# Layer norms: two row tiles in one VectorE operation from the third tile on, the scale vector in ScalarE's activations

## The chip, the cores and the metric

The kernel runs on one core of a Trainium2 chip. The metric is the device time of one execution in microseconds, as the median of several runs.

## The reference, cut to what matters

Two stacks of blocks run one after the other on 256 tokens of width 1024, in float32. The change lies in the second stack, four layers deep, whose layers hold two layer norms each, eight in all.

```python
def layer_norm(x, g, b):
    xf = x.astype(jnp.float32)
    mu = jnp.mean(xf, -1, keepdims=True)
    var = jnp.mean(jnp.square(xf - mu), -1, keepdims=True)
    return ((xf - mu) * lax.rsqrt(var + LN_EPS) * g + b).astype(x.dtype)

for i in range(DEPTH_2):                       # 4 layers
    h = mixer(x)                               # gla, mla or conv
    x = layer_norm(ALPHA * x + h, ln_g[i, 0], ln_b[i, 0])
    x = layer_norm(ALPHA * x + sq_relu_mlp(x, mlp_w1[i], mlp_w2[i]), ln_g[i, 1], ln_b[i, 1])
    x = x + jax.nn.sigmoid(x @ ple_w_gate[i]) * (p[i] @ ple_w_proj[i])
```

## The kernel before

The state is kept with the 1024 features on partitions, as eight row tiles of 128 x 256 (features x tokens). Every product is made of three matmuls of halves: each operand is cut into a rounded high half and a low half that holds the rest, and high x high, low x high and high x low are summed. ScalarE makes high halves (`w_hi`, `a_hi`) and VectorE low halves (`w_lo`, `a_lo`); weights arrive in slots of 1024 rows x 256 columns and are cut two slots ahead. `product_norm` is the second product of a mixer or MLP with the layer norm behind it: the sums for mean and variance come from matmuls with ones, mean and inverse root are spread to all partitions in PSUM banks, and then each of the eight row tiles in `z` is centred, scaled, and written by ScalarE twice, as `a_hi` and as the new state `xt`, after which VectorE makes `a_lo`. The product that follows (`w1` of the MLP or the gate of `ple`) takes the row tiles k = 0 to 7 in order; for each it waits for `done[k]`, and does six matmuls (three for each of two output tiles).

Of the kernel before, what the change touches and what calls it, by code (L numbers as in the profile page):

```python
# [22 lines left out]
F32 = mybir.dt.float32  # L23
F32R = mybir.dt.float32r
I32 = mybir.dt.int32
ALU = mybir.AluOpType
ACT = mybir.ActivationFunctionType
AX = mybir.AxisListType

P = 128  # L30
D = 1024
DK = D // P
T = 256
# [180 lines left out]
def build(nc, A, out, upto=99):  # L214

    with ExitStack() as ctx:
        def sb(name, shape, dt=F32, scope=ctx):
            return scope.enter_context(nc.sbuf_tensor(name, shape, dt))
# [10 lines left out]
        xt = sb("xt", [P, DK, TT])  # L229
        a_hi = sb("a_hi", [P, DK, TT], F32R)  # L230
        a_lo = sb("a_lo", [P, DK, TT], F32R)
# [23 lines left out]
        with ExitStack() as h:  # L255
            h_hi = sb("h_hi", [P, 16, TT], F32R, h)
            h_lo = sb("h_lo", [P, 16, TT], F32R, h)
            z = sb("z", [P, DK, TT], F32, h)
# [10 lines left out]
        with ExitStack() as h:  # L269
# [3 lines left out]
            bias = sb("bias", [P, 2, NA_HEADS, T], F32, h)  # L273
# [73 lines left out]
        def walk(who, e):  # L347

            S = Signals(sems)
            pe, act, dve, pool, sp = (who == x for x in ("pe", "act", "dve", "pool", "sp"))  # L350
# [437 lines left out]
            def halves_of(x):  # L788
                return x.rearrange("p (h t) -> p h t", h=2)

            def in_halves(pair):
                return banks[:, pair[0]:pair[1] + 1:pair[1] - pair[0], 0:T // 2]
# [84 lines left out]
            def vec(name, row, n=1):  # L877
                return cols[:, COL[name] + row:COL[name] + row + n]
# [560 lines left out]
            def product_norm(w, kgs, rhs, row):  # L1439
# [9 lines left out]
                tile = lambda t: z[:, t, 0:T]  # L1449
# [4 lines left out]
                far, root, quarter = (5, 6), (4, 7), T // 4  # L1454
# [190 lines left out]
                S.pe.n += 1  # L1645
                far_done = S.pe.n

                def centre_tile(k):

                    if dve:  # L1650
                        e.tensor_tensor(halves_of(tile(k)), halves_of(tile(k)), in_halves(far), ALU.subtract).then_inc(S.dve.sem, 1)
                    S.dve.n += 1
                    centred[k] = S.dve.n

                if dve:
                    e.wait_ge(S.act.sem, S.act.n)
# [18 lines left out]
                centred, scaled, done = {}, {}, {}  # L1675
                if dve:
                    e.wait_ge(S.pe.sem, far_done)
                    e.wait_ge(S.dve_evicted.sem, base + 8)
                centre_tile(0)
                centre_tile(1)  # L1680
                if dve:
                    e.wait_ge(S.pe.sem, rooted)
                for k in range(DK + 1):
                    if k < DK:
                        if dve:
                            e.wait_ge(S.dve.sem, centred[k])
                            e.scalar_tensor_tensor(out=halves_of(tile(k)), in0=halves_of(tile(k)), scalar=vec("ln_g_2", row + k),  # L1687
                                                   in1=in_halves(root), op0=ALU.mult, op1=ALU.mult).then_inc(S.dve.sem, 1)
                        S.dve.n += 1
                        if act:  # L1690
                            e.wait_ge(S.dve.sem, S.dve.n)
                            e.activation(a_hi[:, k, 0:T], tile(k), ACT.Identity, bias=vec("ln_b_2", row + k)).then_inc(S.act.sem, 1)
                            e.activation(xt[:, k, 0:T], tile(k), ACT.Identity, bias=vec("ln_b_2", row + k)).then_inc(S.act.sem, 1)
                        S.act.n += 2
                        scaled[k] = S.act.n - 1
                    if k:
                        m = k - 1
                        if dve:
                            e.wait_ge(S.act.sem, scaled[m])
                            e.scalar_tensor_tensor(out=a_lo[:, m, 0:T], in0=tile(m), scalar=vec("ln_b_2", row + m),  # L1700
                                                   in1=a_hi[:, m, 0:T].bitcast(F32), op0=ALU.add, op1=ALU.subtract).then_inc(S.dve.sem, 1)
                        S.dve.n += 1
                        done[m] = (S.dve, S.dve.n)
                    if k + 2 < DK:
                        centre_tile(k + 2)
                at.a_ready = done
                ahead(last_slot, None, 0, (1,))

            def mlp(i):

                base = Counts(a=S.act_evicted.n, d=S.dve_evicted.n, h=S.hidden_hi.n, l=S.hidden_lo.n)

                def squared_relu(i, p, per, used, b, ms):
                    if act:
                        for m in ms:
                            e.wait_ge(S.slot_used.sem, used(m))
                            e.wait_ge(S.dve_evicted.sem, val(base.d + 2 * p - 1 + m, i, 2 * per))
                            e.activation(tmp_g[:, m, 0:T], b[m][:, 0:T], ACT.Relu).then_inc(S.act_evicted.sem, 1)  # L1718
                    if dve:
                        for m in ms:  # L1720
                            e.wait_ge(S.act_evicted.sem, val(base.a + 2 * p + m + 1, i, 2 * per))
                            e.wait_ge(S.hidden_hi.sem, val(base.h + 2 * p - 1 + m, i, 2 * per))
                            e.wait_ge(S.hidden_lo.sem, val(base.l + 2 * p - 1 + m, i, 2 * per))
                            e.tensor_tensor(tmp_y[:, m, 0:T], tmp_g[:, m, 0:T], tmp_g[:, m, 0:T], ALU.mult).then_inc(S.dve_evicted.sem, 1)

                gemm(A["mlp_w1_2"][i], [(0, DK)], 16, 4, a_op(T), squared_relu, S.act_evicted,
                     after=lambda i, p, per: cut_hidden(i, p, per, T, (base.d, base.h)))
                for s in (S.dve_evicted, S.hidden_hi, S.hidden_lo):
                    s.n += 32
                at.lag = (2, 2)  # L1730
                hidden_ready(32)
                if dve:
                    e.wait_ge(S.act.sem, S.act.n)
                    e.wait_ge(S.dve.sem, S.dve.n)
                product_norm(A["mlp_w2_2"][i], [(8 * g, 8) for g in range(4)],
                             lambda k: (h_hi_f[:, k * T:k * T + T], h_lo_f[:, k * T:k * T + T]), (i * 2 + 1) * DK)
# [99 lines left out]
            def out_product(w, i):  # L1836

                if act or dve:
                    border()
                product_norm(w, [(0, DK)], a_op(T), i * 2 * DK)  # L1840
# [684 lines left out]
```

## Time and profile before

| what | value |
|---|---|
| three runs | 3267.02, 3254.95, 3269.36 us; median 3267.02 us |
| span of the profiled execution, first to last instruction | 3252.7 us |
| PE (TensorE matmul) busy | 3041.1 us, 93% |
| DVE (VectorE) busy | 1679.5 us, 52% |
| ACT (ScalarE) busy | 1353.6 us, 42% |
| mean granted TensorE clock | 0.960 of full |

The profiled execution's time is not listed apart from the three runs; its span stands in the table. Busy shares are averages over the whole span, and stages differ. In the timeline a row's bracket gives the idle time ahead of an instruction on its engine and, behind the arrow, the instruction that ended it.

### The profile page before, as it was taken

The numbers are of one execution on the slowest core, as the hardware profiler recorded it, in microseconds if no ns is written. First come the engines' busy times: TensorE is split into PE (matmuls) and PEld (weight loads), VectorE is DVE, ScalarE is ACT, GpSimd is POOL, SyncE is SP. The second block draws the span as 40 slices with busy tenths as digits, with TensorE's granted clock in tenths as the row PEclk, the third lists the DMA queues.
The fourth block names the chain that finished last, engine by engine and source line by source line (L and its number), as shares of the span: only waits on it lengthen the run. The fifth ranks groups of instructions, "written<-read, shape, count | busy, mean of one in ns | idle before, by whom it ended". The sixth has DMA issues, their size and how long they took to land. (4 is left out here: it accounts for less than half of the span.)

```text
span 3252.7 us, 52824 instructions
## 1 busy us (share of the span) xinstructions
PE 3041.1 (93%) x21680; PEld 2676.5 (82%) x21680; DVE 1679.5 (52%) x2538; ACT 1353.6 (42%) x2092; POOL 230.6 (7%) x318
## 2 busy tenths in 40 slices
PE   6999989989999899997889899998999999989998
PEld 4777858657777688876789889998799889988998
DVE  3222264553222633235655557656675687556765
ACT  3222242532222432233455455546464555454644
POOL 1111015101110000011300000000000000000000
PEclk9999989989999899998989999999899999999999
DMA  8555244135554232344245543644265446543553
GB/s 290 164 172 181 91 145 126 40 130 164 172 181 134 87 104 90 108 152 125 67 155 188 169 149 117 195 156 138 67 206 187 160 147 198 193 142 117 167 183 104
DMA packets 406475, 476.80 MB, mean 147 GB/s; under 512 B 11084, under 2 KB 383388, under 8 KB 406282
## 3 DMA queue, kind: packets, MB, share of 16 engines
q1 hardware_dynamic: 380176, 389.05, 37.2%
q0 software_dynamic: 25248, 84.71, 8.5%
q8 instruction: 143, 2.34, 0.3%
q14 instruction: 50, 0.41, 0.0%
q10 hardware_dynamic: 858, 0.29, 0.0%
HBM read 470.71 MB, written 4.84 MB: 146 GB/s over the span
## 5 line engine op out<-in xcount | busy, mean ns | idle before, releaser
L422 DVE TENSOR_TENSOR w_lo<-w_raw,w_hi 128x1024 fp32r<-128x1024 f32 x734 | 897.5, 1229 | 1245.3 <-ACT w_hi L419 1244.2
L430 PE MATMUL bank<-a_hi,w_hi 128*128 128x256 f32 (+1 forms) x3864 | 1243.1, 322 | 57.7 <-DVE a_lo L1434 16.4
L431 PE MATMUL bank<-a_lo,w_hi 128*128 128x256 f32 (+1 forms) x3864 | 1228.3, 318 | 0.0
L432 PE MATMUL bank<-a_hi,w_lo 128*128 128x256 f32 (+1 forms) x3864 | 1227.4, 318 | 0.0
L419 ACT ACTIVATE w_hi<-w_raw 128x1024 fp32r<-128x1024 f32 x734 | 770.5, 1056 | 969.1 <-PE bank L432 950.0
L430 PEld LDWEIGHTS bank<-a_hi,w_hi 128*128 128x128 f32 x3864 | 743.1, 192 | 133.2 <-issue 76.3
L432 PEld LDWEIGHTS bank<-a_hi,w_lo 128*128 128x128 f32 x3864 | 743.2, 192 | 50.4
L431 PEld LDWEIGHTS bank<-a_lo,w_hi 128*128 128x128 f32 x3864 | 744.0, 193 | 47.9
L430 PE MATMUL bank<-h_hi,w_hi 128*128 128x256 f32 (+1 forms) x1728 | 544.4, 315 | 0.0
L432 PE MATMUL bank<-h_hi,w_lo 128*128 128x256 f32 (+1 forms) x1728 | 539.5, 312 | 0.0
L431 PE MATMUL bank<-h_lo,w_hi 128*128 128x256 f32 (+1 forms) x1728 | 539.4, 312 | 0.0
L430 PEld LDWEIGHTS bank<-h_hi,w_hi 128*128 128x128 f32 x1728 | 325.7, 188 | 29.9 <-issue 7.4
L432 PEld LDWEIGHTS bank<-h_hi,w_lo 128*128 128x128 f32 x1728 | 324.7, 188 | 21.1
L431 PEld LDWEIGHTS bank<-h_lo,w_hi 128*128 128x128 f32 x1728 | 324.9, 188 | 20.0
L491 POOL DMA_DIRECT2D m_raw<-in_w_mod x128 | 95.6, 751 | 1149.9 <-PE bank L502 1009.2
L633 ACT ACTIVATE h_hi<-tmp_y 128x256 f32 (+3 forms) x216 | 94.9, 478 | 84.6 <-DVE tmp_y L686 83.7
L637 DVE TENSOR_TENSOR h_lo<-tmp_y,h_hi 128x256 f32 (+3 forms) x216 | 99.4, 502 | 11.0 <-ACT h_hi L633 9.4
L1718 ACT ACTIVATE tmp_g<-bank 128x256 f32<-128x256 f32 x128 | 49.0, 383 | 129.1 <-PE bank L432 129.1
L769 PE MATMUL bank<-tmp_g,ones 128*32 128x64 f32 (+1 forms) x1040 | 52.3, 291 | 48.8 <-ACT tmp_g L804 46.2
L430 PE MATMUL bank<-w_hi,a_hi 128*128 128x256 f32 (+1 forms) x288 | 83.8, 291 | 12.6 <-DVE v_g L758 9.0
L1137 POOL DMA_DIRECT2D xt<-in_p x4 | 2.9, 734 | 1282.7 <-DVE a_lo L1434 674.6
L707 ACT ACTIVATE z<-bank 128x512 f32<-128x512 f32 (+1 forms) x48 | 25.2, 526 | 154.1 <-PE bank L432 154.1
(289 smaller groups left out, 2286.4 us busy)
## 6 DMA issues: line engine op xcount, KB each, us to landing
w_raw<-in_mlp_w SPq DMA_DIRECT2D x128, 1024.0 KB, 5.3
w_raw<-in_w_ffn_gate_up SPq DMA_DIRECT2D x88, 1024.0 KB, 5.2
m_raw<-in_w_mod POOLq DMA_DIRECT2D x128, 512.0 KB, 4.8
w_raw<-in_w_ffn_down SPq DMA_DIRECT2D x32, 1024.0 KB, 5.9
w_raw<-in_gla_w_in SPq DMA_DIRECT2D x24, 1024.0 KB, 5.3
w_raw<-in_w_in SPq DMA_DIRECT2D x16, 1024.0 KB, 5.9
w_raw<-in_ple_w_gate SPq DMA_DIRECT2D x16, 1024.0 KB, 5.2
w_raw<-in_w_ffn_down SPq DMA_DIRECT2D x16, 768.0 KB, 5.7
```

Source lines behind the costliest of these rows:

```text
L419: e.activation(w_h, raw, ACT.Copy).then_inc(S.hi_ready.sem, 1)
L422: e.tensor_tensor(w_l, raw, w_h.bitcast(F32), ALU.subtract).then_inc(S.lo_ready.sem, 1)
L430: e.matmul(dst, hi, rhs_hi, start=start, stop=False)
L431: e.matmul(dst, hi, rhs_lo, start=False, stop=False)
L432: return e.matmul(dst, lo, rhs_hi, start=False, stop=stop)
L491: e.dma_start(m_raw[:, half, :, :], w[:, k0:k0 + 4, ms * SC:ms * SC + SC] if i is None else w[:, k0:k0 + 4, bass.ds(e.snap(i * (per * SC) ...
L633: e.activation(hidden_at(h_hi_f, p, m, i, per, n), tmp_y[:, m, 0:n], ACT.Copy).then_inc(S.hidden_hi.sem, 1)
L637: e.tensor_tensor(hidden_at(h_lo_f, p, m, i, per, n), tmp_y[:, m, 0:n], hidden_at(h_hi_f, p, m, i, per, n).bitcast(F32), ALU.subtract).the ...
L707: e.activation(dst, b[m][:, 0:n], ACT.Copy).then_inc(S.act_evicted.sem, 1)
L769: mm = e.matmul(dst[32 * g:32 * g + 32, 0:w], ones[:, 0:32], src[:, g * w:g * w + w], start=start, stop=stop)
L1137: e.dma_start(dst, src).then_inc(side_sem, 16)
L1718: e.activation(tmp_g[:, m, 0:T], b[m][:, 0:T], ACT.Relu).then_inc(S.act_evicted.sem, 1)
```

## The change

From tile 2 on, mean, root and low half are done for two row tiles at a time. The multiplication with `ln_g_2` leaves VectorE for these tiles: it becomes the scale operand of ScalarE's two activations. The low half is taken as `xt - a_hi`, so it is made after `xt`, and one wait covers the four activations of a pair. Tiles 0 and 1 are centred together and keep the other operations as they were. `two_halves(p)` is `z[:, 2p:2p+2, 0:T]` with the tokens split in two, and `for_two` repeats the spread vector for both tiles.

```diff
-                centre_tile(0)
-                centre_tile(1)
+                centre_pair(0)
                 if dve:
                     e.wait_ge(S.pe.sem, rooted)
-                for k in range(DK + 1):
-                    if k < DK:
-                        if dve:
-                            e.wait_ge(S.dve.sem, centred[k])
-                            e.scalar_tensor_tensor(out=halves_of(tile(k)), in0=halves_of(tile(k)), scalar=vec("ln_g_2", row + k),
-                                                   in1=in_halves(root), op0=ALU.mult, op1=ALU.mult).then_inc(S.dve.sem, 1)
-                        S.dve.n += 1
...
-                    if k + 2 < DK:
-                        centre_tile(k + 2)
+                def centre_pair(p):
+                    if dve:
+                        e.tensor_tensor(two_halves(p), two_halves(p), for_two(far), ALU.subtract).then_inc(S.dve.sem, 1)
...
+                def scale_pair(p):
+                    if dve:
+                        e.wait_ge(S.dve.sem, centred[p])
+                        e.tensor_tensor(two_halves(p), two_halves(p), for_two(root), ALU.mult).then_inc(S.dve.sem, 1)
+                    S.dve.n += 1
+                    for k in (2 * p, 2 * p + 1):
                         if act:
...
+                            if k == 2 * p:
+                                e.wait_ge(S.dve.sem, S.dve.n)
+                            for dst in (a_hi, xt):
+                                e.activation(dst[:, k, 0:T], tile(k), ACT.Identity, bias=vec("ln_b_2", row + k),
+                                             scale=vec("ln_g_2", row + k)).then_inc(S.act.sem, 1)
                         S.act.n += 2
...
+                    scaled[2 * p] = S.act.n
+                def low_pair(p):
+                    if dve:
+                        e.wait_ge(S.act.sem, scaled[2 * p])
+                        e.tensor_tensor(a_lo[:, 2 * p:2 * p + 2, 0:T], xt[:, 2 * p:2 * p + 2, 0:T], a_hi[:, 2 * p:2 * p + 2, 0:T].bitcast(F32),
+                                        ALU.subtract).then_inc(S.dve.sem, 1)
+                    S.dve.n += 1
+                    for k in (2 * p, 2 * p + 1):
+                        done[k] = (S.dve, S.dve.n)
...
+                apart(0)
+                apart(1)
+                apart_low(0)
+                centre_pair(1)
+                apart_low(1)
+                scale_pair(1)
+                centre_pair(2)
+                scale_pair(2)
+                low_pair(1)
+                centre_pair(3)
+                scale_pair(3)
+                low_pair(2)
+                low_pair(3)
                 at.a_ready = done
                 ahead(last_slot, None, 0, (1,))
```

`apart(k)` and `apart_low(k)` hold the former operations for one tile: scale on VectorE, two activations, and the low half from `z`, `ln_b_2` and `a_hi`.

## Rows read from the trace of the kernel before

**Rows 1.** Timeline of TensorE in the last norm: start us, us, instruction, [idle before <-releaser].
```profile
3219.37 0.55 PE L430 MATMUL bank<-a_hi,w_hi 128*128 128x256 f32 x1 [1.91 <-DVE a_lo L1700]
...
3222.07 0.41 PE L430 MATMUL bank<-a_hi,w_hi 128*128 128x256 f32 x1
...
3225.24 0.28 PE L430 MATMUL bank<-a_hi,w_hi 128*128 128x256 f32 x1
```

**Rows 2.** Timeline of VectorE in the same stretch.
```profile
3217.91 0.41 DVE L1651 TENSOR_TENSOR z<-z,bank 128x256 f32<-128x256 f32 x1
...
3218.63 0.48 DVE L1700 SCALAR_TENSOR_TENSOR a_lo<-z,cols,a_hi 128x256 fp32r<-128x256 f32 x1
...
3227.04 1.23 DVE L422 TENSOR_TENSOR w_lo<-w_raw,w_hi 128x1024 fp32r<-128x1024 f32 x1 [0.86 <-ACT w_hi L419]
```

**Rows 3.** Timeline of ScalarE: the first two activations of the same norm.
```profile
3218.03 0.51 ACT L1692 ACTIVATE a_hi<-z,cols 128x256 fp32r<-128x256 f32 x1 [1.87 <-DVE z L1687]
3218.45 0.49 ACT L1693 ACTIVATE xt<-z,cols 128x256 f32<-128x256 f32 x1
```

More of the change, by code:

```diff
@@ L1646, in product_norm @@
                 far_done = S.pe.n
-                def centre_tile(k):
+                two = lambda p: z[:, 2 * p:2 * p + 2, 0:T]
+                two_halves = lambda p: two(p).rearrange("p m (h t) -> p m h t", h=2)
+                for_two = lambda pair: in_halves(pair).unsqueeze(1).to_broadcast([P, 2, 2, T // 2])
+                def centre_pair(p):
                     if dve:
-                        e.tensor_tensor(halves_of(tile(k)), halves_of(tile(k)), in_halves(far), ALU.subtract).then_inc(S.dve.sem, 1)
+                        e.tensor_tensor(two_halves(p), two_halves(p), for_two(far), ALU.subtract).then_inc(S.dve.sem, 1)
                     S.dve.n += 1
-                    centred[k] = S.dve.n
+                    centred[p] = S.dve.n
                 if dve:
@@ L1678, in product_norm @@
                     e.wait_ge(S.dve_evicted.sem, base + 8)
-                centre_tile(0)
-                centre_tile(1)
+                centre_pair(0)
                 if dve:
                     e.wait_ge(S.pe.sem, rooted)
-                for k in range(DK + 1):
-                    if k < DK:
-                        if dve:
-                            e.wait_ge(S.dve.sem, centred[k])
-                            e.scalar_tensor_tensor(out=halves_of(tile(k)), in0=halves_of(tile(k)), scalar=vec("ln_g_2", row + k),
-                                                   in1=in_halves(root), op0=ALU.mult, op1=ALU.mult).then_inc(S.dve.sem, 1)
-                        S.dve.n += 1
-                        if act:
-                            e.wait_ge(S.dve.sem, S.dve.n)
-                            e.activation(a_hi[:, k, 0:T], tile(k), ACT.Identity, bias=vec("ln_b_2", row + k)).then_inc(S.act.sem, 1)
-                            e.activation(xt[:, k, 0:T], tile(k), ACT.Identity, bias=vec("ln_b_2", row + k)).then_inc(S.act.sem, 1)
-                        S.act.n += 2
[L1695 to L1703, printed above, removed]
-                    if k + 2 < DK:
-                        centre_tile(k + 2)
@@ new lines, in apart @@
+                def apart(k):
+                    if dve:
+                        e.wait_ge(S.dve.sem, centred[0])
+                        e.scalar_tensor_tensor(out=halves_of(tile(k)), in0=halves_of(tile(k)), scalar=vec("ln_g_2", row + k),
+                                               in1=in_halves(root), op0=ALU.mult, op1=ALU.mult).then_inc(S.dve.sem, 1)
+                    S.dve.n += 1
+                    if act:
+                        e.wait_ge(S.dve.sem, S.dve.n)
+                        e.activation(a_hi[:, k, 0:T], tile(k), ACT.Identity, bias=vec("ln_b_2", row + k)).then_inc(S.act.sem, 1)
+                        e.activation(xt[:, k, 0:T], tile(k), ACT.Identity, bias=vec("ln_b_2", row + k)).then_inc(S.act.sem, 1)
+                    S.act.n += 2
+                    scaled[k] = S.act.n - 1
@@ new lines, in apart_low @@
+                def apart_low(k):
+                    if dve:
+                        e.wait_ge(S.act.sem, scaled[k])
+                        e.scalar_tensor_tensor(out=a_lo[:, k, 0:T], in0=tile(k), scalar=vec("ln_b_2", row + k),
+                                               in1=a_hi[:, k, 0:T].bitcast(F32), op0=ALU.add, op1=ALU.subtract).then_inc(S.dve.sem, 1)
+                    S.dve.n += 1
[4 more added lines that the diff above has]
+                        e.tensor_tensor(two_halves(p), two_halves(p), for_two(root), ALU.mult).then_inc(S.dve.sem, 1)
+                    S.dve.n += 1
+                    for k in (2 * p, 2 * p + 1):
+                        if act:
+                            if k == 2 * p:
+                                e.wait_ge(S.dve.sem, S.dve.n)
+                            for dst in (a_hi, xt):
+                                e.activation(dst[:, k, 0:T], tile(k), ACT.Identity, bias=vec("ln_b_2", row + k),
+                                             scale=vec("ln_g_2", row + k)).then_inc(S.act.sem, 1)
+                        S.act.n += 2
+                    scaled[2 * p] = S.act.n
@@ new lines, in low_pair @@
+                def low_pair(p):
+                    if dve:
+                        e.wait_ge(S.act.sem, scaled[2 * p])
+                        e.tensor_tensor(a_lo[:, 2 * p:2 * p + 2, 0:T], xt[:, 2 * p:2 * p + 2, 0:T], a_hi[:, 2 * p:2 * p + 2, 0:T].bitcast(F32),
+                                        ALU.subtract).then_inc(S.dve.sem, 1)
+                    S.dve.n += 1
+                    for k in (2 * p, 2 * p + 1):
+                        done[k] = (S.dve, S.dve.n)
+                apart(0)
```

## The prediction

> Eight layer norms end in this code, and each hands its rows to a product on TensorE. TensorE stands still until the first low half, resumes 1.9 us later at half clock and takes the row tiles in order, reaching the third, tile 2, at 3222.07 in the last norm, 2.7 us after it resumed [rows 1]. VectorE's finishing is therefore on the path only where a row tile comes later than TensorE wants it.
>
> The change takes three single operations per tile (starts about 0.4 us apart) and makes pairs of them. From 0.41 us for 256 columns and 1.23 us for 1024 [rows 2] I estimate 0.68 us for 512, so VectorE saves about 2 us per norm. But that is not the scarce thing. Tiles 0 and 1 stay single, so TensorE resumes when it did, at best 0.06 us earlier. Tile 2 gets later: VectorE first does the first low half, the paired mean, the second low half and the paired scale, to about 3220.7. Then the paired low half waits for four activations, 0.4 us apart [rows 3], because both tiles' copies to xt now stand ahead of it: about 3222.4. With 0.68 us of its own and the 0.26 us between the old low half's end and TensorE [rows 1, 2] TensorE gets tile 2 at about 3223.35, 1.3 us late. Tiles 4 and 6 then come about on time at half clock. Eight norms give 10.3 us.
>
> On top, TensorE works at half clock for 5.9 us after it resumes [rows 1]. If the new pause starts that stretch anew, some 4 us more are worked at half clock, about 1.8 us each, 14 us in all; I take a quarter to a half of it.
>
> The strongest way to not slower: the half clock ends at the old moment and so the pause costs only half its length, or later waits absorb it, about 3268 us.
>
> I forecast slower, 3280 us, range 3264 to 3298. Chances: faster by over 0.5% 0.04, within 0.5% 0.54, slower by over 0.5% 0.42.

## The result and the profile after

The changed kernel takes 3275.95 us in the median of six runs (3270.46 to 3282.39), the kernel before 3257.74 us in six runs (3252.09 to 3269.36). The ratio is 1.0055 with a 95% interval of 1.0036 to 1.0075: about 18 us slower.

The page after, span, busy times and the granted clock of TensorE in 40 slices:

```profile
span 3280.5 us, 52744 instructions
...
PE 3059.7 (93%) x21680; PEld 2690.6 (82%) x21680; DVE 1671.9 (51%) x2458; ACT 1360.4 (41%) x2092; POOL 231.2 (7%) x318
...
PEclk9999989989999899998989999998799899999999
```

VectorE has 80 instructions fewer and is busy 7.6 us less than before, and this buys nothing: the kernel got longer. The waits of TensorE in the second stack say where (engine line waited for: us in total, times, longest us):

```profile
PE bank L430 <- DVE a_lo L1705: 14.8, 8, 1.8
PE bank L430 <- DVE a_lo L1730: 12.3, 12, 1.3
...
PE bank L784 <- DVE r_tmp L1672: 6.9, 8, 0.9
```

The first row is the old pause ahead of tile 0 (L1705 is the single low half), 1.9 us in the kernel before [rows 1] and 1.85 us now. The second row is new: L1730 is the paired low half, and TensorE waits for it 12.3 us in all: 10.6 us at tile 2 of the eight norms, 1.7 us at tiles 4 and 6 of two of them. In the last norm, which answers to the rows of before, TensorE's timeline now reads:

```profile
3245.61 0.55 PE L430 MATMUL bank<-a_hi,w_hi 128*128 128x256 f32 x1 [1.85 <-DVE a_lo L1705]
...
3248.09 0.41 PE L432 MATMUL bank<-a_hi,w_lo 128*128 128x256 f32 x1
3249.84 0.58 PE L430 MATMUL bank<-a_hi,w_hi 128*128 128x256 f32 x1 [1.32 <-DVE a_lo L1730]
...
3254.41 0.28 PE L430 MATMUL bank<-a_hi,w_hi 128*128 128x256 f32 x1
```

Tile 2 came 2.70 us behind tile 0 before [rows 1], and now 4.23 us, 1.53 us later. (The bracket shows 1.32 us, as it counts only from the end of the matmul ahead, which lasts 0.41 us; matmuls that follow each other without a wait start 0.21 us apart.) Before, the low half of tile 2 was ready 0.7 us ahead of its matmul, which started at 3222.07:

```profile
3220.88 0.48 DVE L1700 SCALAR_TENSOR_TENSOR a_lo<-z,cols,a_hi 128x256 fp32r<-128x256 f32 x1
```

The first matmul of 0.28 us, at the full clock, comes 8.8 us behind tile 0; it was 5.9 us [rows 1]. VectorE and ScalarE in the same norm of the changed kernel:

```profile
3245.27 0.68 DVE L1655 TENSOR_TENSOR z<-z,bank 128x512 f32<-128x512 f32 x1
3245.87 0.48 DVE L1705 SCALAR_TENSOR_TENSOR a_lo<-z,cols,a_hi 128x256 fp32r<-128x256 f32 x1
3246.26 0.68 DVE L1714 TENSOR_TENSOR z<-z,bank 128x512 f32<-128x512 f32 x1
...
3249.09 0.69 DVE L1730 TENSOR_TENSOR a_lo<-xt,a_hi 128x512 fp32r<-128x512 f32 x1 [0.83 <-ACT xt L1721]
```

```profile
3246.98 0.60 ACT L1721 ACTIVATE a_hi<-z,cols 128x256 fp32r<-128x256 f32 x1 [0.95 <-DVE z L1714]
3247.49 0.59 ACT L1721 ACTIVATE xt<-z,cols 128x256 f32<-128x256 f32 x1
3247.98 0.59 ACT L1721 ACTIVATE a_hi<-z,cols 128x256 fp32r<-128x256 f32 x1
3248.47 0.58 ACT L1721 ACTIVATE xt<-z,cols 128x256 f32<-128x256 f32 x1
```

The high half of tile 2 is there at 3247.58; the low half starts 1.5 us later, when the fourth activation has ended, and VectorE stands idle for 0.83 us ahead of it. So the order of VectorE's own operations is not what holds it back here.

Both traces hold the same 21,680 matmuls in the same order, so they can be set against each other one by one. From the last matmul ahead of a norm's tile 0 to the 130th behind it (some 19 to 22 us) the eight norms together take 18.9 us longer: 11.2 us is the later start at tile 2, and 7.7 us comes behind it. Of those 7.7 us, 1.7 us are waits at tiles 4 and 6 in two norms, and the rest, about 6 us, is work at the lower clock. The table by stretches shows that clock: 11 us from tile 0 on, for norms 1, 5, 6 and 8 (columns: stretch, its length, PE busy (matmuls), granted clock, DMA share, GB/s). Before:

```profile
2001.20:2012.20 11.00, 11.00 (x74) 0.75 0.05 12
...
2670.43:2681.43 11.00, 11.00 (x75) 0.76 0.06 16
2856.37:2867.37 11.00, 10.98 (x78) 0.84 0.08 16
...
3219.37:3230.37 11.00, 11.00 (x71) 0.74 0.01 1
```

After, the same norms:

```profile
1999.51:2010.51 11.00, 9.67 (x52) 0.59 0.01 1
...
2691.22:2702.22 11.00, 8.81 (x58) 0.85 0.01 1
2882.80:2893.80 11.00, 8.85 (x59) 0.87 0.02 3
...
3245.61:3256.61 11.00, 9.67 (x53) 0.60 0.00 0
```

Over all eight norms the mean granted clock of these stretches falls from 0.80 to 0.66, and 433 matmuls are in them instead of 608. In six norms half clock was granted for 10.2 us around the pause (before: 6.8 us in seven, 3.4 us in one); in the other two (norms 5 and 6) it ended as TensorE's wait for tile 2 began or while it lasted, and there TensorE, now faster, had to wait at tiles 4 and 6 too.

The profiled execution was the slowest of the six, 3282.39 us, and its span is 27.8 us over that of before. The part that the norms do not hold lies mostly in the attention of the second layer, slice 29 of the clock line above with its 7. Before, and after, 50 us of it:

```profile
2283.00:2333.00 50.00, 48.49 (x270) 0.83 0.13 44
```

```profile
2288.00:2338.00 50.00, 49.55 (x194) 0.59 0.02 6
```

It is not put down to the change: with mean and root in pairs and the low half apart (first experiment below) the same 50 us had a clock of 0.66, and that kernel's median is within 0.2% of before; and the changed kernel without the scale vector (second experiment), which keeps the paired low half, had 0.80 there.

### The profile page after: what moved, and what is told of

Its sections match the earlier page's. It is cut to its first block and busy times, and to the rows that moved or that the text cites. A ratio compares the mean times of both kernels' runs of the same rounds, so it can differ in the third digit from the quotient of the medians.

```text
span 3280.5 us, 52744 instructions
## 1 busy us (share of the span) xinstructions
PE 3059.7 (93%) x21680; PEld 2690.6 (82%) x21680; DVE 1671.9 (51%) x2458; ACT 1360.4 (41%) x2092; POOL 231.2 (7%) x318
```

## The experiments

Theory 1: the paired low half, which waits for four activations, brings tile 2 late, and the pause also prolongs the half clock. Rivals: the 512-column operations make the tiles late (theory 2); the slower activations do (theory 3); a pause does not move the clock (theory 4). All four kernels ran beside the kernel before, whose median was 3256.72 us in 35 runs; the ratio of the change is the one given above. "Stretch" is the sum over eight norms of what the aligned matmuls took more than before, in one profiled execution of each kernel. The diffs of the first and the last experiment are condensed, with several lines put in one.

| kernel | later at tile 2, us | stretch, us | ratio to before, 95% |
|---|---|---|---|
| the change | +11.2 | +18.9 | 1.0055 (1.0036 to 1.0075) |
| low half per tile, gain left out | -0.5 | +1.4 | 1.0010 (0.9995 to 1.0024) |
| change without the scale vector | +8.8 | +13.9 | 1.0047 (1.0028 to 1.0066) |
| before, with the pause alone | +12.3 | +16.6 | 1.0046 (1.0032 to 1.0060) |
| low half per tile, gain kept | +2.1 | +6.6 | 1.0019 (1.0000 to 1.0039) |

### Low half per tile, from z

```diff
-                            for dst in (a_hi, xt): e.activation(..., bias=vec("ln_b_2", row + k), scale=vec("ln_g_2", row + k))
+                            for dst in (a_hi, xt): e.activation(..., bias=vec("ln_b_2", row + k))
+                        scaled[k] = S.act.n - 1
-                def low_pair(p):
+                def low_one(k):            # waits for scaled[k]: (z + ln_b_2) - a_hi, 256 columns
-                scale_pair(2); low_pair(1); centre_pair(3); scale_pair(3); low_pair(2); low_pair(3)
+                low_one(2); scale_pair(2); low_one(3); centre_pair(3); low_one(4); scale_pair(3); low_one(5); low_one(6); low_one(7)
```

> Mean and root of tiles 2 to 7 stay in pairs on VectorE; the low half is made per tile again, from z right behind that tile's a_hi. The gain ln_g is left out for these tiles, so that the activations carry no scale vector. Theory 1 (the loss comes from the paired low half, which waits for four activations, and from the half clock that the pause prolongs): TensorE gets tile 2 about when it wants it, no wait over 0.1 us at tile 2, the stretch behind the eight norms back to that of the kernel before within 2 us in sum, time at 0.998 to 1.001 of before. Theory 2 (the 512-column operations themselves make the tiles late): the pause at tile 2 stays at 0.7 us or more and over half of the 18 us remains, 1.003 or more.

Measured: 3263.06 us median, ratio 1.0010; no wait at tile 2 in any norm, 1.4 us in the stretches. VectorE still does mean and root on 512 columns, and the clock is back (norms 1, 5, 6 and 8):

```profile
2009.35:2020.35 11.00, 11.00 (x73) 0.74 0.05 13
...
2691.42:2702.42 11.00, 10.94 (x76) 0.87 0.06 12
2880.97:2891.97 11.00, 11.00 (x78) 0.80 0.08 13
...
3243.85:3254.85 11.00, 10.98 (x76) 0.84 0.01 1
```

Theory 2 falls: the paired mean and root are not what costs. Two things of the change are missing here, the pairing of the low half and the scale vector; the experiments below part them. The time lies at the upper end of what theory 1 expected.

### The change without the scale vector

```diff
-                                e.activation(dst[:, k, 0:T], tile(k), ACT.Identity, bias=vec("ln_b_2", row + k),
-                                             scale=vec("ln_g_2", row + k)).then_inc(S.act.sem, 1)
+                                e.activation(dst[:, k, 0:T], tile(k), ACT.Identity, bias=vec("ln_b_2", row + k)).then_inc(S.act.sem, 1)
```

> The changed kernel, but the activations of tiles 2 to 7 carry no scale vector (the gain ln_g is left out for them); the paired low half and its wait stay. Theory 1: each of the activations starts 0.40 instead of 0.50 us behind the last, so the pause at tile 2 shrinks by 0.4 us, from 1.33 to about 0.95; the half clock is still prolonged in most norms; 11 to 16 us over before, 1.0035 to 1.005. Theory 3 (the slower activations are the main cause): the pause is gone, within 3 us of before.

Measured: 3272.34 us median, ratio 1.0047; the wait at tile 2 is 0.95 us in seven norms and 1.2 us in one, and half clock lasts 10.2 us in five norms, 6.8 us in two and 3.4 us in one. The activations, first in the changed kernel, then without the vector (duration ns min/median/max):

```profile
L1721 ACT ACTIVATE a_hi<-z,cols x48: 583/587/604, 2000.9 to 3252.1; 128x256 fp32r<-128x256 f32 x48
```

```profile
L1721 ACT ACTIVATE a_hi<-z,cols x48: 491/494/510, 2008.1 to 3239.9; 128x256 fp32r<-128x256 f32 x48
```

Theory 3 falls as the main cause: with activations as fast as before, 13.9 of the 18.9 us remain. The scale vector has a share, 2.4 of the 11.2 us at tile 2 and 5.0 of the 18.9 us, that the times alone could not show: the intervals of the two ratios overlap.

### The pause alone, in the kernel before

```diff
+                done[2] = done[4]
                 at.a_ready = done
```

> The kernel before, with one line more: TensorE takes tile 2 only when tile 4's low half is made. Nothing else changes on VectorE or ScalarE. The rows of before give a pause of about 1.75 us at tile 2, 14 us in eight norms. Theory 1 (a pause there also makes the half clock last longer): granted half clock of 10 instead of 7 us in most norms, and 22 to 30 us in sum, 1.007 to 1.009. Theory 4 (the clock rises at its old moment and the pause costs only its length or less): 7 to 14 us, 1.002 to 1.0045.

Measured: 3274.24 us median, ratio 1.0046. The wait at tile 2 is 1.37 us in every norm (its matmul starts 1.57 us later, not 1.75), and the stretches are 16.6 us longer, which lies between the two ranges: the clock is prolonged as theory 1 says, and costs less than it expected. Half clock lasts 10 us in six norms and 3.4 us in two (norms 1, 5, 6 and 8):

```profile
2001.22:2012.22 11.00, 9.63 (x54) 0.62 0.06 12
...
2682.46:2693.46 11.00, 9.63 (x71) 0.87 0.06 16
2868.52:2879.52 11.00, 9.63 (x54) 0.63 0.07 16
...
3233.62:3244.62 11.00, 9.63 (x54) 0.63 0.00 0
```

So a pause of TensorE alone, with every operation of VectorE and ScalarE as before, reproduces both the loss and the clock. Theory 4 falls for the six norms. In the two with the short half clock the stretch is only 1.2 and 0.5 us longer; in the six it is 2.0 to 3.0 us.

### Low half per tile, with the gain

```diff
-                def low_pair(p):
+                def low_one(k):            # waits for tile k's own two activations: xt - a_hi, 256 columns
-                low_pair(1); centre_pair(3); scale_pair(3); low_pair(2); low_pair(3)
+                low_one(2); low_one(3); centre_pair(3); scale_pair(3); low_one(4); low_one(5); low_one(6); low_one(7)
```

> The changed kernel with all that it computes, but the low half is made per tile, as xt minus a_hi, and waits for the two activations of its own tile only. Theory 1: tile 2 comes after two activations of 0.5 us instead of four and 256 instead of 512 columns, so the pause shrinks from 1.33 to about 0.55 us, 4.5 us in eight norms; with the half clock prolonged in some of them 4 to 13 us over before, 1.001 to 1.004. Theory 2 (512-column mean and root make the tiles late) expects little of it: 14 us or more remain.

Measured: 3266.11 us median, ratio 1.0019; 6.6 us in the stretches. Tile 2 comes only 0.27 us late per norm, less than the 0.55 us expected, and half clock is nowhere longer than 6.8 us; instead tile 4 waits up to 0.7 us in the norms where the clock rose early, as in the last one:

```profile
3230.86 0.55 PE L430 MATMUL bank<-a_hi,w_hi 128*128 128x256 f32 x1 [1.85 <-DVE a_lo L1705]
...
3236.47 0.38 PE L430 MATMUL bank<-a_hi,w_hi 128*128 128x256 f32 x1 [0.68 <-DVE a_lo L1730]
```

Everything of the change but the pairing of the low half is in this kernel, and two thirds of the loss in the stretches are gone.

## Why the prediction was right

The main cause of the 18 us is that the third row tile reaches TensorE late in each of the eight norms, because one low half for two tiles waits for four activations; the pause costs 11.2 us itself and keeps TensorE at half clock (1.2 of 2.4 GHz) for longer, which with a few later waits costs another 7.7 us. The low half is the part of a row tile that VectorE makes last and TensorE waits for; it now starts when ScalarE has ended the fourth activation of a pair, 1.5 us after the high half of tile 2 is there. Giving the unchanged kernel such a pause and nothing else made it 0.46% slower (0.32 to 0.60), against 0.55% (0.36 to 0.75) for the change; keeping mean and root in pairs but making the low half per tile right behind its high half, with the gain left out, came to 0.10% (-0.05 to 0.24). In the three kernels with a wait of 0.95 us or more at tile 2 (the change, the change without the scale vector, the kernel before with the pause added) half clock lasted 10.2 us in six, five and six of the eight norms; in the three others, whose wait there was nothing or up to 0.43 us, in none.

Point by point:

- That VectorE's saving would buy nothing held. In the kernel before, TensorE waited for no low half behind that of tile 0, but for 0.16 us in one norm, and that of tile 2 was ready 0.7 us early; time saved behind tile 0 had no wait to shorten. The saving itself was put too high: VectorE's busy time fell by 7.6 us, under 1 us per norm where about 2 us were expected. The 2 us match the durations of the single operations (0.41, 0.47 and 0.48 us for six tiles, less nine operations of 0.68 us), but these overlap; by starts 0.4 us apart, eighteen of them less the nine give 1.1 us. The 0.68 us for 512 columns were right (0.68 to 0.69).
- That TensorE would resume at the old moment, at best 0.06 us earlier, held: its pause ahead of tile 0 is 1.85 us, and was 1.91.
- That tile 2 would be 1.3 us late, 10.3 us in eight norms, held closely: 1.3 to 1.5 us, 11.2 us in all. This is luck in part, as two errors in it worked against each other, 0.4 us one way and 0.2 us the other. The four activations were priced at their old distance, 0.40 us; with the scale vector they start 0.49 to 0.51 us apart and last 0.59 instead of 0.49 us, so the last ends 0.4 us later. But the way from the low half's end to the waiting matmul, taken as 0.26 us from the first tile, was 0.06 us at tile 2 (in the last norm 3249.78 to 3249.84).
- That tiles 4 and 6 would come about on time at half clock held in six norms. In the two where full clock came early, TensorE waited 0.3 us at tile 4 and 0.5 us at tile 6.
- That the pause would prolong the half clock was carried as a quarter to a half of 14 us, 3.5 to 7 us. Six of eight norms had 10.2 us of half clock, where most had 6.8 us before, and the work behind tile 2 cost 6 us beyond the later waits: the mechanism and the upper part of its price were right. The 14 us themselves, eight times 1.8, were too high, and the share taken of them was a guess: in the six norms the stretch behind tile 2 took 0.3 to 1.3 us longer, and in the other two nothing beyond the waits. The length of 5.9 us was read in the last norm, the longest of the eight; by the granted clock half clock ended 5.8 us behind tile 0 there and 2.8 to 5.4 us behind it in the others.
- The strongest way to not slower, that the half clock ends at the old moment, did not come about in these six norms. In the two norms of the changed kernel where full clock came early, the loss was 2.2 and 2.0 us all the same, with the waits at tiles 4 and 6. In the two such norms of the kernel with the pause alone, which has no such waits, it was 0.5 and 1.2 us instead of 2 to 3 us, so that mechanism exists, but it was the rarer case.

The forecast of 3280 us was made from a median before of 3267.02 us, 13 us more. Its own terms, 10.3 us at tile 2 and 3.5 to 7 us of half clock, add up to 13.8 to 17.3 us, or 3281 to 3284 us, so the stated time lies a little below its sum. The later comparison, six runs of each kernel, put before at 3257.74 us and after at 3275.95 us, 18 us more. The start was thus 9 us too high and the difference 5 us too small, mostly for what comes behind tile 2 (7.7 us, where 13 us leave 2.7 us for it); that the forecast lies only 4 us from the measured time is luck in part. The larger chance, 0.54, went to a change within 0.5% and 0.42 to slower by more; the measured 0.55% (0.36 to 0.75) does not decide between the two.

Two shares are smaller than the main one. Leaving out only the scale vector took 2.4 us off the 11.2 us at tile 2, and 5.0 us off the 18.9 us in all. Making the low half per tile with the gain kept left 6.6 of the 18.9 us that the matmuls behind the eight norms had taken longer (the whole kernel: 0.19% over before, 0.00 to 0.39). What decides in a given norm whether the half clock lasts 3.4 or 10.2 us was not tried and stays open.

## What to carry to other kernels

Pairing operations saves the engine that issues them, but it also makes the first of a pair wait for the second; ask at which moment the consumer wants each piece, and pair only where the consumer is behind. Where TensorE has just resumed at half clock, price a new short pause above its length: here 11.2 us of pauses cost 18.9 us, though single norms paid less than the pause where full clock came early. And when a wait moves behind more operations of another engine, price those operations in the form that they will have, with all their operands.

## What the hardware showed

- A scale vector made a 128x256 activation that already had a bias vector 0.093 us longer (0.494 to 0.587 us), and consecutive ones started 0.49 to 0.51 instead of 0.40 us apart. The Trainium skill, "ScalarE: Activation LUTs", section "What ACT_TABLE_LOAD costs", says that each operand of one value per partition adds about 93 ns; the two traces agree with it.
- A pause of 1.3 us that began 2.9 us after TensorE had resumed at half clock (1.2 GHz) was followed by half clock to 8.5 to 9.1 us after the resumption in six norms, where before it had ended at 2.8 to 5.8 us. In the two norms where full clock (2.4 GHz) had come before the pause was over, at 2.9 and 3.3 us, it stayed.
- From the end of the low half that it waited for, the first matmul behind the norm started 0.26 us later in each of the eight norms, and the one at tile 2, of the same form, 0.05 to 0.06 us later. What makes the difference was not tried.
